# All weights of a transformer layer in one array with permuted rows, loaded by GpSimd's indirect transfers

## The chip, the cores and the metric

The kernel runs on the 8 NeuronCores of one Trainium2 chip. Each core has a matrix engine (TensorE, PE in the profile), a vector engine (VectorE, DVE), an activation engine (ScalarE, ACT), GpSimd (POOL), a sync engine (SyncE, SP) and 16 DMA engines that move data between HBM and the core's own memory, SBUF, which has 128 partitions. Every core works on 32 of the 256 tokens and reads its own copy of all the weights. The metric is the time on the device, in microseconds (us), of the slowest core.

## The reference

One encoder layer on x of 256 tokens by 2048 channels, in float32:

```
h = LN_emb(x)
[q_a|k_a|v_a|q_d|k_d|v_d] = h @ w_in
A = headwise_rms(DilatedMixture(q_a, k_a, v_a))            # 12 heads of 128
B = (1 - lambda_init) * headwise_rms(DiffAttn(q_d, k_d, v_d))   # 4 heads
h = LN1(alpha * h + [A || B] @ w_out)
h = LN2(alpha * h + PEER(h))
PEER: q = h @ w_query; scores against 2 x 128 sub-keys per head (8 heads);
      the 16 best of the 16 x 16 sums name 16 experts per head;
      y = sum over the 128 picks of gate * gelu(u_expert . h) * v_expert
```

`u` and `v` are tables of 16384 rows of 2048 float32 (8 KB a row).

## The kernel before

**Tiles.** The weights w_in, w_out and w_query are cut into 80 tiles of 128 rows by 2048 float32, 1 MB each: 4 of `w_k_rot`, 16 of `w_q`, 12 of `w_k`, 16 of `w_v`, 16 of `w_out`, 16 of `w_query`, used in this order (the first eight alternate between `w_k_rot` and `w_q`, and then `w_k` and `w_q` come in groups). In the code V0 is the number of the first `w_v` tile, O0 that of the first `w_out` tile and E0 that of the first `w_query` tile. They go through a ring of 16 slots in SBUF (`ring`, `SLOTS`). Tile n may be loaded when tile n-16 has been used; `wait_used` waits for that on the semaphores `k_used` and `w_used`, which the matmuls raise. Each slot has its own semaphore for "loaded" (`w_in`, `wait_tile`).

**Who issues what.** SyncE's queue holds, in order, the two halves of x, then all 80 tile loads (`load`, L351), with the sub-keys (`keysT`, L478) between the last `w_out` tile and the first `w_query` tile. Each load is a plain transfer: partition p receives row p of the tile, 8 KB. ScalarE's queue issues the small constants first (`cst`, `own_mask`, `head_row`). GpSimd's queue has four small powers to -0.5 for the norms (two at L493 for the embedding norm, one at L498 for the heads' norm, one at L500 for LN1), two fills of zeros (L496), and then 64 indirect transfers (L520, L516), each of which gives every partition one 8 KB row of `u` or `v` that the picks name; for the last of them there are two half-width ones. They land in 19 slots (`rows`): 3 that lie over `hT` and others, free by then, and the 16 slots of the weight ring.

**Order of the work.** TensorE: transposes of h (L1084), rotated keys (L1096) and the first queries (L1106) from the first eight tiles; then the attention scores by way of the keys' weights (L1174, L1059, L1207); the values by way of probs times h (L1273) and `w_v` (L1299); then `w_out` (L1053). LN1 follows on VectorE, with GpSimd's power L500 inside (L915 to L926). Then `w_query` (L1376) in two units of 8 tiles; each unit is followed by scores (L1394) and, on VectorE, by the choice of 16 experts (L969 to L1006), after which GpSimd may issue that unit's 16 gathers of `u`. VectorE multiplies each gathered `u` row with h (L1031, 32 times), TensorE adds up the `v` rows (L1410, 32 times), and LN2 and the store close the program. At the start VectorE makes three small constants (L700 to L703), then, for each half t of x, the statistics (L708 to L711), for which GpSimd computes the root (L493); ScalarE normalizes half 0 and VectorE half 1.

The line that loads a tile, which the change replaces:

```
return eng.dma_start(slot(tile)[:], source).then_inc(w_in[tile % SLOTS], 16)
```

Of the kernel before, what the change touches and what calls it, by code (L numbers as in the profile page):

```python
# [33 lines left out]
P = 128  # L34
# [55 lines left out]
SLOTS = 16  # L90

# [25 lines left out]
def core_order(core):  # L117

    return (np.arange(S) + OWN * core) % S

# [44 lines left out]
def encoder_layer(nc, x, constants, log_counts, w_k_rot, w_k, w_q, w_v, w_out, w_query, head_rows, ln_gains,  # L165
# [5 lines left out]
    def take(name, shape, dt=F32):  # L171
        size = 4 * int(np.prod(shape[1:]))
        t = nc.alloc_sbuf_tensor_at(name, shape, dt, offset=at[0])
        at[0] += size + -size % 32
        return t
# [22 lines left out]
    neg_max = take("neg_max", [P, BATCHES])  # L198
    emb_shift = take("emb_shift", [P, 1])
# [48 lines left out]
    head_row = over("head_row", [1, 4 * DH], SMALL + 6 * KB)  # L248
    own_mask = over("own_mask", [OWN, S], SMALL + 8 * KB)
# [49 lines left out]
    x_in = [sem(f"x_in{t}") for t in range(T)]  # L299
    const_in, mask_in, head_row_in, gain_rows_in, keys_in = (sem(n) for n in (  # L300
# [40 lines left out]
    def load(eng, tile):  # L341
        if tile < FRONT:
            i, j = divmod(tile, 2)
            source = w_k_rot[i] if j == 0 else w_q[i]
        elif tile < V0:
            g, j = divmod(tile - Q0, GROUP)
            source = w_q[g * QUERY_TILES + j] if j < QUERY_TILES else w_k[g * KEY_TILES + j - QUERY_TILES]
        else:
            source = next(array[tile - first] for array, first in (
                (w_query, E0), (w_out, O0), (w_v, V0)) if tile >= first)  # L350
        return eng.dma_start(slot(tile)[:], source).then_inc(w_in[tile % SLOTS], 16)  # L351

# [112 lines left out]
    with nc.Block() as block:  # L465

        @block.sync
        def _(sp):
# [3 lines left out]
            for tile in range(ALL_TILES):  # L472
                if tile >= SLOTS:
                    wait_used(sp, tile - SLOTS)
                load(sp, tile)
                if tile == O0 - 1 + SLOTS:

                    sp.dma_start(keysT[:], keys_t).then_inc(keys_in, 16)  # L478
# [6 lines left out]
        def _(pool):  # L485
# [3 lines left out]
            nc.gpsimd.memset(mhalf[:], -0.5).then_inc(fills, 1)  # L489
            pool.wait_ge(fills, 2)  # L490
# [4 lines left out]
            for zeros in (q_rest, q_rot):  # L495
                nc.gpsimd.memset(zeros[:], 0.0).then_inc(map_zeros, 1)  # L496
            pool.wait_ge(o_eps, 1)
# [993 lines left out]
```

## Time and profile before

| | |
|---|---|
| median of 3 runs | 474.83 us (474.38 to 475.43) |
| the profiled execution | 475.43 us |
| its span, first to last instruction, slowest core (7) | 473.6 us |
| spans of the 8 cores | 469.6 to 473.6 us |
| moved by DMA | 155.01 MB, mean 327 GB/s |
| busy: PE, DVE, ACT, POOL | 64%, 32%, 11%, 21% |

The span is the stretch that the trace covers; 1.8 us of the profiled execution's time lie around it. The profile cuts the span into 40 slices of 11.8 us and gives each engine's busy share in tenths; for the DMA engines it also gives the bytes moved, as GB/s. Times in the rows below are counted from the start of the span of core 7.

### The profile page before, as it was taken

The page shows a single profiled execution, that of the slowest core. Times are in us where ns is not written, and L with a number is a line of the kernel's source. Part 1 is how long each engine was busy: PE and PEld are TensorE (multiplying, and loading weights), DVE is VectorE, ACT ScalarE, POOL GpSimd, SP SyncE. Part 2 cuts the span into 40 slices and gives each one's busy share as a digit, 9 for nine tenths or more (in the row PEclk, how much of TensorE's full clock was granted, in tenths as well). Part 3 has the DMA queues.
Part 4 walks back from the last instruction along what each step waited for, and adds up shares of the span by engine and source line. Part 5 has one row for each costly group of instructions (what it writes and reads, how often), then busy time and mean ns, then how long its engine had stood idle before and what let it go on. Part 6 is the DMA issues. An engine that isn't in the chain of part 4 may idle for free.

```text
span 473.6 us, 6579 instructions; the slowest of 8 cores (469.6 to 473.6 us)
## 1 busy us (share of the span) xinstructions
PE 302.9 (64%) x2910; PEld 148.4 (31%) x2910; DVE 151.9 (32%) x319; ACT 54.3 (11%) x130; POOL 99.9 (21%) x79
## 2 busy tenths in 40 slices
PE   0899999899999999899777401000000466666683
PEld 0454347374577555442323100000000122222141
DVE  2400262422321111200107089998777100000003
ACT  1421212112121211210001010000000100000000
POOL 0100000000000000000001758889388322300000
PEclk9999999999999999978655555555555555555578
DMA  7999999999999999999999999999999999999991
GB/s 223 336 339 346 342 341 341 326 328 336 338 339 348 348 340 321 329 345 343 338 347 339 331 316 345 342 339 343 345 345 322 322 343 344 345 335 344 345 307 45
DMA packets 21855, 155.01 MB, mean 327 GB/s; under 512 B 2449, under 2 KB 2865, under 8 KB 3138
## 3 DMA queue, kind: packets, MB, share of 16 engines
q1 hardware_dynamic: 12096, 87.17, 54.4%
q0 software_dynamic: 9360, 67.11, 41.6%
q8 instruction: 23, 0.38, 0.3%
q10 hardware_dynamic: 370, 0.30, 0.3%
q14 instruction: 6, 0.05, 0.0%
HBM read 154.31 MB, written 0.26 MB: 326 GB/s over the span
## 4 chain that ended last, share of the span: by engine, by line
PE 48%; another core or an unknown queue 24%; DMA 7%; DVE 5%; ACT 1%; issue 1%; POOL 0%; DVEq 0%; ACTq 0%
PE bank L1410 12%; PE bank L1207 7%; DMA ring<-w_query 7%; PE bank L1273 6%; PE bank L1174 5%; PE bank L1053 3%; PE bank L1299 3%; PE bank L1106 3%; PE bank L1059 2%; PE bank L1376 2%; PE bank L1423 1%; PE bank L1338 1%; PE bank L1318 1%; PE bank L1214 0%
## 5 line engine op out<-in xcount | busy, mean ns | idle before, releaser
L1410 PE MATMUL bank<-rows,spread_coef 128*32 128x256 f32 x512 | 58.7, 603 | 116.7 <-DMA rows<-peer_v,pick_row 115.3
L1031 DVE CUSTOM_DVE_ANT_0 rows<-rows,x_rep 128x2048 f32<-128x2048 f32 x32 | 72.2, 2290 | 11.2 <-DMA rows<-peer_u,pick_row 11.2
L1410 PEld LDWEIGHTS bank<-rows,spread_coef 128*32 128x32 f32 x512 | 18.2, 152 | 156.2 <-DMA rows<-peer_v,pick_row 140.4
L520 POOL DMA_INDIRECT rows<-peer_v,pick_row x31 | 49.6, 1601 | 41.6 <-PE bank L1410 26.0
L520 POOL DMA_INDIRECT rows<-peer_u,pick_row x32 | 44.3, 1386 | 44.8 <-DVE pick_row L1006 36.8
L498 POOL TENSOR_TENSOR rms<-rms,mhalf 128x4 f32<-128x4 f32 x1 | 1.0, 1016 | 181.3 <-DVE rms L907 181.3
L934 DVE BATCH_NORM_STATS2 last_stats<-bank 128x6 f32<-128x256 f32 x2 | 0.9, 432 | 97.7 <-PE bank L1410 97.7
L1273 PE MATMUL bank<-probsT,h 128*128 128x512 f32 (+2 forms) x76 | 31.6, 545 | 0.0
L1376 PE MATMUL bank<-ring,h1T 128*32 128x256 f32 x256 | 23.6, 536 | 12.3 <-DMA ring<-w_query 9.1
L1096 PE MATMUL bank<-ring,hT 128*128 128x512 f32 x64 | 30.9, 626 | 0.3 <-ACT hT L543 0.3
L1207 PE MATMUL bank<-hT,qwT_even 128*128 128x256 f32 x96 | 25.8, 393 | 0.0
L1174 PE MATMUL bank<-ring,qT_rest 32*32 32x512 f32 x416 | 22.1, 600 | 1.2 <-ACT qT_rest L571 0.7
L1106 PE MATMUL bank<-ring,hT 128*32 128x128 f32 x512 | 18.1, 276 | 1.4 <-ACT qT_rot L576 1.4
L1207 PEld LDWEIGHTS bank<-hT,qwT_even 128*128 128x128 f32 x96 | 16.5, 190 | 7.1 <-issue 4.1
L1207 PE MATMUL bank<-hT,qwT_odd 128*128 128x256 f32 x64 | 18.2, 397 | 0.0
L1376 PEld LDWEIGHTS bank<-ring,h1T 128*32 128x32 f32 x256 | 10.1, 147 | 24.9 <-DMA ring<-w_query 12.4
L1299 PE MATMUL bank<-ring,zT 128*32 128x128 f32 x512 | 17.3, 276 | 0.9 <-ACT zT L543 0.8
L902 DVE TENSOR_SCALAR zT<-bank,cst 128x384 f32<-128x384 f32 x8 | 5.4, 677 | 36.7 <-PE bank L1273 36.7
L1299 PEld LDWEIGHTS bank<-ring,zT 128*32 128x32 f32 x512 | 13.1, 109 | 11.3 <-issue 11.2
L1096 PEld LDWEIGHTS bank<-ring,hT 128*128 128x128 f32 x64 | 12.0, 198 | 14.4 <-issue 13.7
L1053 PE MATMUL bank<-ring,mixT 128*32 128x512 f32 x128 | 15.9, 661 | 0.0
L1273 PEld LDWEIGHTS bank<-probsT,h 128*128 128x128 f32 x76 | 12.6, 189 | 10.4 <-issue 9.0
(196 smaller groups left out, 269.9 us busy)
## 6 DMA issues: line engine op xcount, KB each, us to landing
ring<-w_q SPq DMA_DIRECT2D x16, 1024.0 KB, 29.9
ring<-w_v SPq DMA_DIRECT2D x16, 1024.0 KB, 28.9
ring<-w_out SPq DMA_DIRECT2D x16, 1024.0 KB, 13.0
ring<-w_query SPq DMA_DIRECT2D x16, 1024.0 KB, 27.2
ring<-w_k SPq DMA_DIRECT2D x12, 1024.0 KB, 31.4
ring<-w_k_rot SPq DMA_DIRECT2D x4, 1024.0 KB, 21.1
h<-x SPq DMA_DIRECT2D x2, 1024.0 KB, 9.7
keysT<-keys_t SPq DMA_DIRECT2D x1, 1024.0 KB, 16.7
```

Of the source, the lines that this page charges most:

```text
L520: nc.gpsimd.indirect_dma_start(rows[g % ROW_SLOTS][:], None, peer_u if g < PICKS else peer_v, bass.IndirectOffsetOnAxis(pick_row[:, k:k + ...
L1031: nc.vector.tensor_tensor_reduce(u_rows[:], u_rows[:], x_rep[:], 1.0, 0.0, ALU.mult, ALU.add, pre[:, k:k + 1]).then_inc(dotted, 1)
L1053: ins = nc.tensor.matmul(out_bank[n * OWN:(n + 1) * OWN, :], stationary, tile[:, n * W:(n + 1) * W], start=start, stop=stop)
L1059: ins = nc.tensor.transpose(out_bank[:, i * P:(i + 1) * P], src[:, i * P:(i + 1) * P], ident)
L1096: ins = nc.tensor.matmul(bank[b][:], hT[:, kt, t * P:(t + 1) * P], rot_weights(kt), start=(kt == 0), stop=(kt == KT - 1))
L1106: ins = nc.tensor.matmul(query_bank(g)[n * OWN:(n + 1) * OWN, 0:DH], hT[:, kt, 0:OWN], slot(query_tile(g, kt))[:, c:c + DH], start=(kt == ...
L1174: ins = nc.tensor.matmul(bank[QW_BANKS[c]][n * OWN:(n + 1) * OWN, :], qT_rest[rows_r, b, n * OWN:(n + 1) * OWN], slot(key_tile(b, tile_of( ...
L1207: nc.tensor.matmul(score_bank(b), qwT(b)[:, kt, :], hT[:, kt, :], start=(kt == 0), stop=False)
L1273: ins = nc.tensor.matmul(z_bank(d)[:, columns], h[:, k, d * P:(d + 1) * P], probsT[:, k, columns], start=(k == 0), stop=(k == T - 1))
L1299: ins = nc.tensor.matmul(bank[b][n * OWN:(n + 1) * OWN, 0:DH], zT[:, kt, i * P + n * OWN:i * P + (n + 1) * OWN], slot(V0 + kt)[:, c:c + DH ...
L1376: ins = nc.tensor.matmul(bank[QUERY_BANK[u]][n * OWN:(n + 1) * OWN, 0:2 * P], h1T[:, i, n_of * OWN:(n_of + 1) * OWN], slot(tile)[:, c:c + ...
L1410: ins = nc.tensor.matmul(bank[V_BANKS[i]][n * OWN:(n + 1) * OWN, 0:HALF_W], spread_coef[:, k, :], rows[(PICKS + k) % ROW_SLOTS][:, c:c + H ...
```

## The change

The host puts the 80 tiles into one array `weights` of 10240 rows of 8 KB, tile after tile in order of use, and permutes the rows inside each tile: what partition p receives lies in row `dram_row(p)` of the tile. With e = 8 * (p // 64) + (p // 4) % 8 and j = 4 * (p // 32 % 2) + p % 4, `dram_row(p)` is 16 * j + e. If DMA engine e serves the eight partitions that have this e, and in order of p, then the 16 engines' j-th rows are 16 neighbours in HBM, 128 KB in one piece. Before, the j-th row of engine e was row 64 * (e // 8) + 4 * (e % 8) + 32 * (j // 4) + j % 4 of the tile.

A plain transfer from SyncE becomes an indirect one from GpSimd, whose row numbers lie in a new table `tile_rows` (128 x 80, uint32). The table is loaded as float32 by ScalarE's queue, ahead of its other constants, and VectorE converts it before anything else it does. GpSimd issues 4 loads (`EARLY`), then the two powers of the embedding norm and the fills, then the loads up to the last `w_out` tile but one, then the heads' power, then the other 17 loads, then the power of LN1 and the gathers as before. SyncE keeps x, `keysT` and half of the output.

```diff
+def dram_row(p):
+    return (p // 32 % 2 * 4 + p % 4) * 16 + p // 64 * 8 + p // 4 % 8
+def shape_rows():
+    return (np.arange(E0 + TILES)[None] * P + dram_row(np.arange(P))[:, None]).astype(np.float32)
...
-        return eng.dma_start(slot(tile)[:], source).then_inc(w_in[tile % SLOTS], 16)
+    def load(tile):
+        return nc.gpsimd.indirect_dma_start(
+            slot(tile)[:], None, weights, bass.IndirectOffsetOnAxis(tile_rows[:, tile:tile + 1], 0)
+            ).then_inc(w_in[tile % SLOTS], 16)
...
-            for tile in range(ALL_TILES):
-                if tile >= SLOTS:
-                    wait_used(sp, tile - SLOTS)
-                load(sp, tile)
-                if tile == O0 - 1 + SLOTS:
-
-                    sp.dma_start(keysT[:], keys_t).then_inc(keys_in, 16)
+            wait_used(sp, O0 - 1)
+            sp.dma_start(keysT[:], keys_t).then_inc(keys_in, 16)
...
+            def loads(first, last):
+                for tile in range(first, last):
+                    if tile >= SLOTS:
+                        wait_used(pool, tile - SLOTS)
+                    load(tile)
+
+            pool.wait_ge(rows_ready, 1)
+            loads(0, EARLY)
             pool.wait_ge(fills, 2)
             for t in range(T):
                 pool.wait_ge(emb_var, t + 1)
...
                 nc.gpsimd.memset(zeros[:], 0.0).then_inc(map_zeros, 1)
+            loads(EARLY, E0 - 1)
             pool.wait_ge(o_eps, 1)
             nc.gpsimd.tensor_tensor(rms[:, 1, :], rms[:, 0, :], mhalf[:, 0:PER], ALU.pow).then_inc(o_root, 1)
+            loads(E0 - 1, ALL_TILES)
             pool.wait_ge(wide_var, 1)
...
         def _(act):
+            act.dma_start(row_numbers[:], numbers).then_inc(numbers_in, 16)
             act.dma_start(cst[:], constants).then_inc(const_in, 16)
...
+            dve.wait_ge(numbers_in, 16)
+            nc.vector.tensor_copy(tile_rows[:], row_numbers[:]).then_inc(rows_ready, 1)
             dve.wait_ge(placed, 2)
```

GpSimd's queue at the start of the program, before. `mhalf` is the constant -0.5, `rstd` holds the variance and then the root, `q_rest` and `q_rot` take the zero fills, `rms` belongs to the heads' norm:

```order
L489 MEMSET mhalf 128x4
L493 TENSOR_TENSOR rstd<-rstd,mhalf 128x1 x2
L496 MEMSET q_rest 128x256
L496 MEMSET q_rot 128x256
L498 TENSOR_TENSOR rms<-rms,mhalf 128x4
```

The same place of the changed kernel, with the first tile loads in it:

```order
L490 MEMSET mhalf 128x4
L355 DMA ring_81<-weights,tile_rows 128x2048
L355 DMA ring_82<-weights,tile_rows 128x2048
L355 DMA ring_83<-weights,tile_rows 128x2048
L355 DMA ring_84<-weights,tile_rows 128x2048
L503 TENSOR_TENSOR rstd<-rstd,mhalf 128x1 x2
L506 MEMSET q_rest 128x256
L506 MEMSET q_rot 128x256
L355 DMA ring_85<-weights,tile_rows 128x2048
```

Four loads now stand ahead of the powers of the embedding norm, and the fifth stands behind the powers and the fills.

GpSimd's queue between the heads' norm and the first gather, before:

```order
L498 TENSOR_TENSOR rms<-rms,mhalf 128x4
L500 TENSOR_TENSOR rstd<-rstd,mhalf 128x1
L520 DMA rows_146<-peer_u,pick_row 128x2048
L520 DMA rows_147<-peer_u,pick_row 128x2048
L520 DMA rows_148<-peer_u,pick_row 128x2048
```

The end of the same stretch in the changed kernel (the rows are the last of the 16 `w_query` loads, LN1's power and the first gathers):

```order
L355 DMA ring_94<-weights,tile_rows 128x2048
L355 DMA ring_95<-weights,tile_rows 128x2048
L355 DMA ring_96<-weights,tile_rows 128x2048
L512 TENSOR_TENSOR rstd<-rstd,mhalf 128x1
L532 DMA rows_148<-peer_u,pick_row 128x2048
```

LN1's power now stands behind all 16 `w_query` loads, the last of which waits for the last `w_out` tile to be used.

## Rows read from the trace of the kernel before

**Rows 1.** The page: slices of the span, tenths busy, and GB/s.

```profile
PE   0899999899999999899777401000000466666683
...
DVE  2400262422321111200107089998777100000003
...
DMA  7999999999999999999999999999999999999991
GB/s 223 336 339 346 342 341 341 326 328 336 338 339 348 348 340 321 329 345 343 338 347 339 331 316 345 342 339 343 345 345 322 322 343 344 345 335 344 345 307 45
```

**Rows 2.** DMA view of 12 to 258 us: only weights and sub-keys.

```profile
DMA packets 11446, 83.33 MB, mean 339 GB/s; under 512 B 1281, under 2 KB 1281, under 8 KB 1297
q1 hardware_dynamic: 11392, 82.97, 99.3%
```

**Rows 3.** DMA view of 268 to 455 us: only gathers by GpSimd.

```profile
DMA packets 8673, 63.18 MB, mean 338 GB/s; under 512 B 965, under 2 KB 965, under 8 KB 965
q0 software_dynamic: 8667, 63.10, 98.7%
```

**Rows 4.** DMA view of 0 to 12 us: issues, count, KB each, median us to landing.

```profile
DMA packets 535, 2.67 MB, mean 223 GB/s; under 512 B 64, under 2 KB 224, under 8 KB 225
h<-x SPq DMA_DIRECT2D x2, 1024.0 KB, 9.7
cst<-constants ACTq DMA_DIRECT2D x1, 98.0 KB, 8.2
own_mask<-log_counts ACTq DMA_DIRECT2D x1, 32.0 KB, 8.7
```

**Rows 5.** Timeline of the start: us, length, engine, work [idle before].

```profile
0.75 0.42 ACTq L527 DMA_DIRECT2D cst<-constants  x1
11.94 0.57 POOL L493 TENSOR_TENSOR rstd<-rstd,mhalf 128x1 f32<-128x1 f32 x1 [10.47 <-DVE rstd L711]
...
19.28 4.98 PE L1096 MATMUL bank<-ring,hT 128*128 128x512 f32 x8 [0.33 <-ACT hT L543]
```

**Rows 6.** Timeline around the first gathers.

```profile
258.94 1.16 POOL L520 DMA_INDIRECT rows<-peer_u,pick_row  x1 [32.70 <-DVE pick_row L1006]
260.37 0.94 POOL L520 DMA_INDIRECT rows<-peer_u,pick_row  x1 [0.27 <-issue]
```

**Rows 7.** DMA view of 261.6 to 262 us: the gathers' first packets.

```profile
q0 software_dynamic: 4, 0.03, 39.7%
```

**Rows 8.** Groups of POOL's instructions, 282 to 350 us.

```profile
L520 POOL DMA_INDIRECT rows<-peer_u,pick_row x16 | 29.1, 1820 | 8.1 <-DVE pick_row L1006 4.1 <-issue 4.0
```

**Rows 9.** SyncE's tile issues, whole span (start, length).

```profile
92.36 42.09 SPq L351 DMA_DIRECT2D ring<-w_v  x16
156.33 44.01 SPq L351 DMA_DIRECT2D ring<-w_out  x16
200.38 0.44 SPq L478 DMA_DIRECT2D keysT<-keys_t  x1
208.87 28.03 SPq L351 DMA_DIRECT2D ring<-w_query  x16
```

**Rows 10.** DMA view of 150 to 158 us.

```profile
ring<-w_out SPq DMA_DIRECT2D x2, 1024.0 KB, 10.4
```

**Rows 11.** Chain of waits, 155 to 172 us: start, length, what.

```profile
159.84 1.01 PE bank L1299 x32
160.86 1.91 PE bank L1273 x4
162.77 1.01 PE bank L1299 x32
```

**Rows 12.** Timeline from the last w_out tile to the first picks.

```profile
207.75 15.90 PE L1053 MATMUL bank<-ring,mixT 128*32 128x512 f32 x128
...
225.47 0.15 DVE L921 TENSOR_SCALAR rstd<-meanvar 128x1 f32<-128x1 f32 x1
225.54 0.74 DVE L923 SCALAR_TENSOR_TENSOR h<-bank,meanvar,gains 128x512 f32<-128x512 f32 x1
225.70 0.55 POOL L500 TENSOR_TENSOR rstd<-rstd,mhalf 128x1 f32<-128x1 f32 x1 [26.64 <-DVE rstd L921]
...
228.95 8.25 PE L1376 MATMUL bank<-ring,h1T 128*32 128x256 f32 x96 [0.68 <-ACT h1T L659]
...
241.61 1.94 PE L1376 MATMUL bank<-ring,h1T 128*32 128x256 f32 x16 [1.79 <-DMA ring<-w_query]
...
267.87 1.93 PE L1376 MATMUL bank<-ring,h1T 128*32 128x256 f32 x16 [3.31 <-DMA ring<-w_query]
```

More of the change, by code:

```diff
@@ L90 @@
 SLOTS = 16
+EARLY = 4
 C_ROPE = 0
@@ L162, in done, with encoder_layer @@
         self.eng.wait_ge(self.sem, self.step(ins))
-def encoder_layer(nc, x, constants, log_counts, w_k_rot, w_k, w_q, w_v, w_out, w_query, head_rows, ln_gains,
+def encoder_layer(nc, x, constants, numbers, log_counts, weights, head_rows, ln_gains,
                   keys_t, peer_u, peer_v, out):
@@ L198, in encoder_layer @@
     neg_max = take("neg_max", [P, BATCHES])
+    tile_rows = take("tile_rows", [P, E0 + TILES], U32)
     emb_shift = take("emb_shift", [P, 1])
@@ L248, in encoder_layer @@
     head_row = over("head_row", [1, 4 * DH], SMALL + 6 * KB)
+    row_numbers = over("row_numbers", [P, E0 + TILES], SMALL + 2 * KB)
     own_mask = over("own_mask", [OWN, S], SMALL + 8 * KB)
@@ L299, in encoder_layer @@
     x_in = [sem(f"x_in{t}") for t in range(T)]
+    numbers_in, rows_ready = sem("numbers_in"), sem("rows_ready")
     const_in, mask_in, head_row_in, gain_rows_in, keys_in = (sem(n) for n in (
@@ L339, in encoder_layer @@
     final_done, stored = sem("final_done"), sem("stored")
[L341 to L350, printed above, removed]
-        return eng.dma_start(slot(tile)[:], source).then_inc(w_in[tile % SLOTS], 16)
+    def load(tile):
+        return nc.gpsimd.indirect_dma_start(
+            slot(tile)[:], None, weights, bass.IndirectOffsetOnAxis(tile_rows[:, tile:tile + 1], 0)
+            ).then_inc(w_in[tile % SLOTS], 16)
     def slot(tile):
@@ L1476 @@
     }
+    parts = {name: shared.pop(name) for name in ("w_k_rot", "w_k", "w_q", "w_v", "w_out", "w_query")}
+    in_order = [parts["w_k_rot" if j == 0 else "w_q"][i] for i in range(ROT_TILES) for j in range(2)]
+    for g in range(GROUPS):
+        if g > 0:
+            in_order += list(parts["w_q"][g * QUERY_TILES:(g + 1) * QUERY_TILES])
+        in_order += list(parts["w_k"][g * KEY_TILES:(g + 1) * KEY_TILES])
+    for name in ("w_v", "w_out", "w_query"):
+        in_order += list(parts[name])
+    weights = np.empty((E0 + TILES, P, D), np.float32)
+    weights[:, dram_row(np.arange(P))] = np.stack(in_order)
+    shared["weights"] = weights.reshape(-1, D)
+    shared["numbers"] = shape_rows()
     tokens = np.asarray(x)[0]
@@ L1482 @@
     nc = _bacc.Bacc("TRN2", target_bir_lowering=False, num_devices=1)
-    order = ["x", "constants", "log_counts", "w_k_rot", "w_k", "w_q", "w_v", "w_out", "w_query", "head_rows", "ln_gains",
+    order = ["x", "constants", "numbers", "log_counts", "weights", "head_rows", "ln_gains",
              "keys_t", "peer_u", "peer_v"]
```

## The prediction

> **What bounds the kernel now.** I read the slices of the whole span first [rows 1]. The DMA line stands at 9 tenths or more in every slice but the first and the last, while PE falls from 9 to 0 after the middle and DVE is busy only in parts. The DMA engines are thus the one resource that is never free. TensorE is as full as they are until slice 17, so in the front half two things run level and the ring of 16 slots ties them together. Next I read the rates: 339 GB/s while only weights move [rows 2], 338 GB/s while only gathers move [rows 3]. 155.01 MB at 339 GB/s are 457 us of the 473.6 us span; the rest is a start without transfers, a slow first 12 us at 223 GB/s [rows 4] and the norm and store behind the last gather. So the time is: when the weights start, plus bytes over rate, plus the tail, as long as the queue never runs dry. It has three thin places. At 156.33 us the first w_out tile is issued after 22 us without an issue (the last w_v tile left at 92.36 + 42.09 = 134.45) [rows 9], and it lands in only 10.4 us [rows 10]. At 208.87 us the w_query tiles start, 8 us after the sub-keys [rows 9]. At 258.94 us the first gather is issued [rows 6], while TensorE still waits for the last w_query tile until 267.87 [rows 12].
>
> **Start: the table of row numbers.** Before, SyncE queued the weights right behind x, so they flowed without a hole. Now they wait for the numbers. ScalarE's first transfer of before was issued at 0.75 us and took 8.2 us to land, between the packets of x [rows 4, 5]; the numbers take its place: 8.95 us. VectorE's conversion of 128 x 80 words costs about 0.2 us, an estimate between its 0.15 us for one column and 0.74 us for 512 [rows 12]; 9.2 us. GpSimd's first gather was issued at 258.94 us and its queue shows 4 packets in the stretch from 261.6 us on [rows 6, 7], 2.7 us later. So the first weight arrives at 9.2 + 2.7 = 11.9 us. Until 12 us there moved 2.67 MB before [rows 4]; now x (2.10), constants and mask (0.13) and numbers (0.04), 2.27 MB. The missing 0.40 MB at 339 GB/s cost 1.2 us, less 0.1 us for what flows after 11.9: **+1.1 us**, and nothing hides it, since the DMA engines set the end. Bounds: if the numbers landed at 6 us the weights would meet the tail of x and the cost is 0; if at 11 us, 3 us.
>
> **Start: GpSimd's powers.** Four loads now stand ahead of the power at L493. A gather holds GpSimd 0.94 us plus 0.27 us to the next [rows 6], so they last until 9.2 + 4 x 1.21 = 14.0 us, where the power ran at 11.94 [rows 5]. VectorE waits for it before the second half of x, ScalarE before it normalizes the first; the first matmul with weights moves from 19.28 [rows 5] to some 21.4 us, +2.1 us for all of TensorE's front half. The cost is nothing as long as the queue stays filled. At 156 us a load on an idle queue would land after 2.7 us plus 3.1 us (1.05 MB at 339 GB/s) = 5.8 us from GpSimd, against 10.4 [rows 10]: 4.6 us of cover. TensorE takes 2.1 of them, the late start of the weights gives 1.1 back; 3.6 us remain. If the cover were gone, each further us of TensorE's delay would cost one. The fifth load comes behind the second power at about 18.5 us, when the four early ones last until 11.9 + 4 x 3.1 = 24.3: no hole.
>
> **Steady state: the issue itself.** A tile needs 3.1 us of DMA, GpSimd 1.21 us to issue it; beside a busy VectorE 1820 ns plus a gap of 0.25 us [rows 8], still under 3.1. The queue of GpSimd has nothing else to do in that time: L498 stands behind loads whose slots are free by then. The sub-keys, alone on SyncE, come no later. Cost 0.
>
> **LN1's power.** It ran at 225.70 us [rows 12] and now stands behind all 16 w_query loads. These can start at 208.87 [rows 9] and last 16 x 1.21 = 19.4 us, to 228.3: +2.6 us for h1, on top of what TensorE's delay brings. In the queue behind it are the gathers, and VectorE, TensorE and ScalarE wait for h1. TensorE then starts w_query at about 231.5 or, with its own 2.1 us, 233.6 in place of 228.95. But it waited for the tiles anyhow: the eighth began at 241.61 after a wait [rows 12]. Six tiles take 8.25 us, so eight take 11 and end at 244.6 instead of 243.5: picks 1.1 us later. The first gather's packets came at 261.6, some 5 us ahead of the end of the weights (267.87 less the last matmuls and landing); 1.1 us is covered. Cost 0.
>
> **The rate.** This term decides the case, and the trace has no row of 16 engines reading neighbours. The nearest rows are the two patterns it has. Weights: 4 rows in a piece per engine, engines 32 KB apart, 339 GB/s. Gathers: every 8 KB row anywhere in a 128 MB table, through the very kind of transfer the change brings, 338 GB/s. If neighbourhood at 8 KB and above mattered, the scattered reads should be worse; they are within 0.3%. I take **0** for the rate. Bounds: the best slices show 348 GB/s, the worst among the weights 321 [rows 1]; over the 247 us of weights that is 247 x (1 - 339/348) = -6.4 us and 247 x (339/321 - 1) = +14 us at the far end; I use a third of the latter, +5 us, since no row holds such a rate for long.
>
> The page HBM Reference of the Trainium skill (Specifications) says that the two cores of a pair share an HBM and get about 358 GB/s each when both stream. Rows 2 and 3 stay 5% below that; at the page's figure the weights would take an estimated 13 us less, were the queue never dry.
>
> **Sum.** 475.43 us of the profiled execution + 1.1 = 476.5. The median of the runs lies 0.6 us under that execution, so 475.9 us.
>
> **Rivals.** *Neighbours are faster.* For: both cores of a pair ask for more than they get; the mean swings between 321 and 348 in slices whose DMA share is the same 9 [rows 1], so packets wait for something outside the engines, and 16 engines with distinct row numbers modulo 16 spread evenly over whatever that is. Against: the scattered rows. Price: at 346 GB/s, 247 x 2% = 5 us less 1.1 = -3.9, 471 us; at 348, -5.3 us. More is hard to get: up to 156 us TensorE sets the pace, and only the 3.6 us of cover can be used; from there it frees a w_v slot every 2.9 us (159.84 to 162.77) [rows 11], which alone allows 358 GB/s. The floor of this case is 468.5 us.
>
> *Neighbours collide.* Sixteen engines in one stretch of 128 KB crowd the same part of HBM. It decides as soon as the rate in the weights falls by 0.3% below 339. Price: 247 us x 1 to 2% = 2.5 to 5 us, plus 1.1: 478.5 to 481 us.
>
> *GpSimd is late.* The 16 w_query loads take 1820 + 250 ns each, as beside L1031, not 1.21 us: 33 us, LN1's power at 242, h1 at 245, the eight tiles done at 256, picks 15 us later at 271.5 and packets at 274, when the weights ended at 267: +7 us, 483 us. It decides from 1.6 us a load on. Against: VectorE is idle in that stretch (0 and 1 tenths) [rows 1], and L1031 was what ran beside the slow ones.
>
> *The change doesn't do what it says.* If GpSimd's transfers give the engines other partitions, or the engines drift apart by several rows, no neighbours are read together. The time is then that of the sum, 475.9 us, since 0 is the rate term there already. The page DMA: Bandwidth & Descriptors of the Trainium skill (The descriptor swizzle) gives just the assignment that `dram_row` uses; no row here can show it.
>
> **How the numbers follow.** The rate stays and the start costs 1.1 us: 0.40 (475.9, from 474.8 to 478). Faster by neighbours: 0.35. Collision: 0.12. GpSimd late: 0.07. Not what it says: 0.06, as the first. About 0.2% (0.95 us) is what a measurement of this kernel can tell from no change; the first case lies on that edge, at +1.1, so its 0.40 and the last 0.06 split into 0.02 faster, 0.23 within, 0.21 slower. Of the 0.35, 0.34 is faster and 0.01 within. Together: faster 0.36, same 0.24, slower 0.40. The range runs from 468.5, the floor of the faster case, to 481: about 0.15 is left out.
>
> **What would show it.** The changed profile should have a hole or a low rate up to 12 us and the first weights at about 11.9 us; L503 at about 14 us; the first weight matmul near 21.4; a rate of 337 to 341 GB/s from 14 to 258 us; landing times near 156 us of 8 us or more; LN1's power at about 228 to 230; the first gather at 259 to 261, before the last w_query tile lands. Wrong would be: a weights rate off 339 by over 1%, a DMA slice under 9 in the middle, or a gather that is issued after the queue has run dry.

## The result and the profile after

| | before | after |
|---|---|---|
| executions | 474.38 to 475.43 us | 481.76 and 483.5 us |
| ratio | | 1.0162 (95%: 1.0144 to 1.0179) |
| the profiled execution | 475.43 us | 481.76 us |
| its span, slowest core | 473.6 us (core 7) | 480.0 us (core 3) |
| median span of cores 0 to 3, 4 to 7 | 471.5, 471.5 us | 478.9, 473.4 us |

The changed kernel is 1.6% slower, about 482.6 us. The forecast was 475.9 us with a range up to 481, so it was wrong; of its cases only the rival "GpSimd is late" (0.07) had a time beyond that. (Two more executions, 497.63 and 508.03 us, had two cores each that were disturbed for over 15 us; ratios here leave such executions out.)

The page of the profile after answers to [rows 1]; its last two lines are a queue and a group of instructions:

```profile
PE   0759989999999899989567701100000466566684
PEclk9998999999999999978757755555555555555578
DMA  7999999999999399999999999999999999999993
GB/s 243 318 332 334 348 349 335 343 328 319 352 343 352 118 316 337 336 345 323 311 331 352 343 333 342 345 323 341 347 341 332 339 339 333 333 334 338 341 330 122
...
q0 software_dynamic: 20880, 151.00, 92.8%
...
L355 POOL DMA_INDIRECT ring<-weights,tile_rows x80 | 75.5, 944 | 157.5 <-PE bank L1314 46.8
```

The DMA line has what the prediction named as the sign of its failure: a slice in the middle that is not 9, the 14th of 12.0 us each (156 to 168 us), with 118 GB/s. PE shows trouble earlier: 7 and 5 in the second and third slice (12 to 36 us), where it had 8 and 9. All 80 loads cost GpSimd 944 ns each. The view of all cores says where the loss is:

```profile
core 3: 480.0 us, clock 0.758
...
core 7: 473.5 us, clock 0.762
die 0 (median of its cores): 478.9 us, clock 0.764
die 1 (median of its cores): 473.4 us, clock 0.763
```

Cores 4 to 7 lost 1.9 us against their median of before, cores 0 to 3 lost 7.4. The program is the same on all eight. So the loss has two parts, and the second is one that a half of the chip has and the other has not.

**The rate** is not it. On core 3, over 12 to 258 us, the view of the DMA engines shows the dry stretch but the same pace beside it:

```profile
GB/s 316 318 306 360 338 334 354 334 344 346 336 342 348 344 330 317 326 342 342 342 352 330 352 325 36 228 308 328 338 348 329 340 350 328 316 312 316 342 318 354
DMA packets 10965, 79.77 MB, mean 324 GB/s; under 512 B 1232, under 2 KB 1233, under 8 KB 1249
```

On core 4, from 14 to 140 us, where nothing runs dry, the same view reads:

```profile
DMA packets 5813, 42.46 MB, mean 337 GB/s; under 512 B 640, under 2 KB 640, under 8 KB 640
```

That is 339 GB/s of before [rows 2] within 0.6%. The page HBM Reference of the Trainium skill (Specifications) gives some 358 GB/s to a core whose neighbour streams too; with rows in the old order or in the new one, neither kernel holds that over the 126 us and more of these views.

**The dry stretch.** Busy time by stretch on core 3 after, with the granted clock, the DMA share and GB/s as the last three columns:

```profile
156.00:162.00 6.00, 5.55 (x22) 3.56 (x21) 1.24 (x5) 0.87 (x3) 0.00 (x0) 1.00 0.59 203
162.00:168.00 6.00, 5.24 (x81) 3.82 (x80) 1.00 (x2) 2.04 (x4) 1.78 (x2) 1.00 0.17 31
```

The same stretches of the kernel before, core 7:

```profile
156.00:162.00 6.00, 6.00 (x87) 3.51 (x78) 1.00 (x2) 1.02 (x2) 0.00 (x0) 1.00 0.99 356
162.00:168.00 6.00, 6.00 (x73) 2.98 (x72) 0.99 (x2) 1.02 (x2) 0.00 (x0) 1.00 0.99 337
```

The 16 engines stood still for (0.41 + 0.83) x 6 = 7.4 us on core 3 (3.4 to 7.5 us on cores 0 to 3, at most 1.2 us on cores 4 to 7). Since the DMA engines set the end, that is most of the loss. Why they stood still, the timeline of core 3 says:

```profile
144.26 0.94 POOL L355 DMA_INDIRECT ring<-weights,tile_rows  x1 [0.27 <-issue]
165.42 0.94 POOL L355 DMA_INDIRECT ring<-weights,tile_rows  x1 [20.23 <-PE bank L1314]
```

After the last `w_v` tile GpSimd waited 20.23 us for TensorE's first product of `w_v` (L1314), and issued at 165.42 what SyncE had issued at 156.33 [rows 9]. TensorE's stages, first matmul of each, show that it was late from the start:

| first matmul | before, core 7 | after, core 3 | after, core 6 |
|---|---|---|---|
| first weights (L1096, now L1111) | 19.28 | 20.19 | 19.8 |
| first scores (L1174, now L1189) | 57.99 | 65.14 | 59.1 |
| `w_v` (L1299, now L1314) | 155.20 | 164.05 | 156.25 |

Core 6 is the least late of its half. Over all cores, `w_v` starts at 162.0 to 165.2 us on cores 0 to 3 and at 156.3 to 158.6 us on cores 4 to 7. From the first weights to the first scores TensorE needs 42.3 to 45.1 us on cores 0 to 3, 39.3 to 39.6 on cores 4 to 7, and 38.2 to 39.2 before.

Of the 8.9 us on core 3, 0.9 are there at the start, 6.2 come between 20 and 65 us, and 1.7 later. What happened in the 6.2 stands in the timeline of core 3 in the middle of the burst of twelve loads:

```profile
29.86 0.60 PE L1099 MATMUL bank<-made,h 128*128 128x128 f32 x3
...
31.13 0.94 POOL L355 DMA_INDIRECT ring<-weights,tile_rows  x1 [0.27 <-issue]
...
32.38 0.27 PE L1099 MATMUL bank<-made,h 128*128 128x128 f32 x1 [1.93 <-issue]
34.60 2.07 ACT L556 ACTIVATE hT<-bank,cst 128x256 f32<-128x256 f32 x4 [13.54 <-remote]
...
35.67 1.08 PE L1121 MATMUL bank<-ring,hT 128*32 128x128 f32 x16 [3.02 <-ACT hT L556]
35.83 0.93 POOL L355 DMA_INDIRECT ring<-weights,tile_rows  x1 [3.76 <-remote]
```

TensorE stood 1.93 us in the middle of four matmuls of one kind ("issue": nothing that the profile shows was waited for; "remote" in the lines: released by another core or by a queue that the profile does not know), ScalarE answered two microseconds late, TensorE stood 3.02 us more for it, and GpSimd itself paused for 3.76 us between two loads. Then the clock follows (same view by stretch, core 3 after; the third column from the right is the granted clock):

```profile
32.00:36.00 4.00, 0.59 (x9) 0.31 (x12) 0.00 (x0) 1.37 (x3) 0.24 (x2) 0.92 1.02 369
36.00:39.00 3.00, 3.00 (x19) 1.44 (x12) 0.00 (x0) 0.67 (x2) 1.70 (x2) 0.53 1.01 341
```

TensorE was nearly idle from 32 to 36 us and then was granted the lower level (1.2 GHz) for 3.4 us, where it does half the work: another 1.7 us. 1.93 + 3.02 + 1.7 = 6.7, against the 6.2 that are missing. Before, the clock stays at its upper level until about 190 us. Cores 0 and 1 show the same dip (6.8 and 3.4 us); core 2 has a row of gaps of 0.4 to 1.1 us on TensorE and no dip; cores 4 to 7 show neither a gap nor a dip, and went through the same loads at one per 1.24 us.

**What came as predicted.** At the start of core 3:

```profile
7.46 0.20 DVE L713 CAST tile_rows<-row_numbers 128x80 uint32<-128x80 f32 x1 [7.46 <-DMA row_numbers<-numbers]
...
7.95 1.22 POOL L355 DMA_INDIRECT ring<-weights,tile_rows  x1 [6.50 <-DVE tile_rows L713]
...
12.85 0.58 POOL L503 TENSOR_TENSOR rstd<-rstd,mhalf 128x1 f32<-128x1 f32 x1
```

The numbers were there at 7.46 us, 1.5 earlier than I had them, and the power ran at 12.85 instead of the forecast 14.0 (before: 11.94 [rows 5]). Core 3 is early in this: over the eight cores the first load starts at 7.34 to 9.74 us (forecast 9.2) and the power at 12.4 to 14.6. In GpSimd's part behind `w_out`, on core 4:

```profile
231.59 0.93 POOL L355 DMA_INDIRECT ring<-weights,tile_rows  x1 [0.30 <-issue]
232.53 0.60 POOL L512 TENSOR_TENSOR rstd<-rstd,mhalf 128x1 f32<-128x1 f32 x1
...
259.88 0.99 POOL L532 DMA_INDIRECT rows<-peer_u,pick_row  x1 [26.75 <-DVE pick_row L1021]
```

LN1's power had stood behind the sixteen loads and came late, but the first gather at 259.88 met a queue that was still full: from 252 to 276 us the DMA engines of this core are idle for 0.2 us.

### The profile page after: what moved, and what is told of

It reads as the page before. It is cut to its first block, busy times and chain, and to the rows that moved or that the text cites. A ratio compares the mean times of both kernels' runs of the same rounds, so it can differ in the third digit from the quotient of the medians.

```text
span 480.0 us, 6581 instructions; the slowest of 8 cores (470.5 to 480.0 us)
## 1 busy us (share of the span) xinstructions
PE 302.0 (63%) x2910; PEld 149.9 (31%) x2910; DVE 150.5 (31%) x320; ACT 54.3 (11%) x130; POOL 175.2 (37%) x159
## 4 chain that ended last, share of the span: by engine, by line
PE 42%; POOL 15%; DMA 10%; another core or an unknown queue 10%; DVE 4%; issue 3%; ACT 2%; DVEq 0%; ACTq 0%
POOL rows L532 14%; DMA rows<-peer_v,pick_row 10%; PE bank L1222 7%; PE bank L1288 6%; PE bank L1425 5%; PE bank L1189 5%; PE bank L1068 3%; PE bank L1314 3%; PE bank L1121 3%; PE bank L1391 2%; PE bank L1074 2%; PE bank L1438 1%; POOL ring L355 1%; PE bank L1353 1%
## 5 line engine op out<-in xcount | busy, mean ns | idle before, releaser
L355 POOL DMA_INDIRECT ring<-weights,tile_rows x80 | 75.5, 944 | 157.5 <-PE bank L1314 46.8
L1046 DVE CUSTOM_DVE_ANT_0 rows<-rows,x_rep 128x2048 f32<-128x2048 f32 x32 | 71.0, 2282 | 0.0
L532 POOL DMA_INDIRECT rows<-peer_u,pick_row x32 | 46.3, 1446 | 51.4 <-DVE pick_row L1021 43.3
L532 POOL DMA_INDIRECT rows<-peer_v,pick_row x31 | 47.4, 1528 | 25.7 <-PE bank L1425 20.0
L1111 PE MATMUL bank<-ring,hT 128*128 128x512 f32 x64 | 31.4, 635 | 0.3 <-ACT hT L556 0.3
L1391 PE MATMUL bank<-ring,h1T 128*32 128x256 f32 x256 | 21.7, 513 | 4.5 <-ACT x_rep L687 2.5
L1189 PE MATMUL bank<-ring,qT_rest 32*32 32x512 f32 x416 | 22.4, 599 | 1.5 <-ACT qT_rest L584 0.7
L1121 PE MATMUL bank<-ring,hT 128*32 128x128 f32 x512 | 19.5, 281 | 4.6 <-ACT hT L556 3.0
L1314 PE MATMUL bank<-ring,zT 128*32 128x128 f32 x512 | 17.3, 276 | 0.9 <-ACT zT L556 0.8
L1121 PEld LDWEIGHTS bank<-ring,hT 128*32 128x32 f32 x512 | 13.4, 111 | 12.3 <-issue 6.3
L1111 PEld LDWEIGHTS bank<-ring,hT 128*128 128x128 f32 x64 | 12.3, 204 | 14.7 <-issue 14.0
L1314 PEld LDWEIGHTS bank<-ring,zT 128*32 128x32 f32 x512 | 13.1, 109 | 11.3 <-issue 11.2
```

The lines of the kernel that those rows point to most:

```text
L355: return nc.gpsimd.indirect_dma_start(slot(tile)[:], None, weights, bass.IndirectOffsetOnAxis(tile_rows[:, tile:tile + 1], 0)).then_inc(w_ ...
L532: nc.gpsimd.indirect_dma_start(rows[g % ROW_SLOTS][:], None, peer_u if g < PICKS else peer_v, bass.IndirectOffsetOnAxis(pick_row[:, k:k + ...
L1046: nc.vector.tensor_tensor_reduce(u_rows[:], u_rows[:], x_rep[:], 1.0, 0.0, ALU.mult, ALU.add, pre[:, k:k + 1]).then_inc(dotted, 1)
L1111: ins = nc.tensor.matmul(bank[b][:], hT[:, kt, t * P:(t + 1) * P], rot_weights(kt), start=(kt == 0), stop=(kt == KT - 1))
L1121: ins = nc.tensor.matmul(query_bank(g)[n * OWN:(n + 1) * OWN, 0:DH], hT[:, kt, 0:OWN], slot(query_tile(g, kt))[:, c:c + DH], start=(kt == ...
L1189: ins = nc.tensor.matmul(bank[QW_BANKS[c]][n * OWN:(n + 1) * OWN, :], qT_rest[rows_r, b, n * OWN:(n + 1) * OWN], slot(key_tile(b, tile_of( ...
```

## The experiments

The theory after the result: a burst of twelve indirect loads stalls all engines of cores 0 to 3, TensorE is some 9 us late, the cover at 156 us is smaller than that, and the queue runs dry. The rivals: the row order; the late start; LN1's power; the lateness is harmless and something else costs; any 80 loads on GpSimd's queue do it. "V" is the first product of `w_v` below. The runs were spread over several chips, on which the kernel before took about 475 to 476.6 us, so each ratio is to the kernel before on the same chip.

**Row order** (`rows_plain`).

```diff
 def dram_row(p):
-    return (p // 32 % 2 * 4 + p % 4) * 16 + p // 64 * 8 + p // 4 % 8
+    return p
```

> The changed kernel with the rows of each tile in their natural order (dram_row(p) = p, on the host and in the table), all else the same: GpSimd still issues 80 indirect loads. The changed kernel took 481.8 and 483.5 us undisturbed, its rate among the weights was 337 to 339 GB/s as before. Theory 1 (the row order does nothing; the loss is TensorE's late front half, caused by who issues the loads): 481 to 484 us, the same rate, the same stall of 3 to 6 us on cores 0 to 3 near 30 us. Rival (neighbouring reads crowd HBM or delay the first tiles): the stall and the loss go, about 476 us.

1.0199 (1.0174 to 1.0224), with the stall and the dry queue on cores 0 to 3 (V 159 to 175 us, against 156 to 159 on the others). The row order is not what costs, and it gives nothing that shows: on cores 4 to 7, from 14 to 140 us, the weights flow at 333 to 337 GB/s, against 337 to 339 with permuted rows. The time is above the 481 to 484 us expected. Core 3, the slowest of the profiled execution, stood a second time at 71 us (1.61 us) and then had the lower clock for another 10.2 us.

**First 16 tiles from SyncE** (`sp_first16`).

```diff
+            for tile in range(SLOTS):
+                sp.dma_start(slot(tile)[:], weights[tile * P:(tile + 1) * P, :]).then_inc(w_first[tile], 16)
...
-            loads(0, EARLY)
...
-            loads(EARLY, E0 - 1)
+            loads(SLOTS, E0 - 1)
```

> The changed kernel, but the first 16 tiles are plain loads on SyncE's queue from natural rows, right behind x; GpSimd loads the other 64 with permuted rows. It takes away the late start, the 4 loads ahead of the powers and the burst of 12 loads at 18 to 33 us at once. Theory 1 (the whole loss is in the first 40 us): 474 to 476 us, TensorE's w_v stage starts near 155 us on every core as before, no dry queue near 160 us. Rival (GpSimd's loads cost in the steady state too, by latency or by rate): 478 us or more, with w_v tiles still late.

1.0138 (1.0109 to 1.0166). The stall at 30 us was gone, but a new wait took its place: from about 50 us on tiles of two queues share the engines, and TensorE waits 2.2 us at 58 us and 2.9 us at 83 us for a weight tile, a wait that the kernel before does not have. V came to 157 to 163 us and the queue ran dry on both halves of the chip. So this run changes two things, and decides nothing on the burst.

**The burst, paced** (`paced`), and with it three variants: rows in order (`paced_plain`), the first four tiles from SyncE (`paced_sp4`), and LN1's power ahead of the last 8 `w_query` loads (`paced_pow8`).

```diff
-            loads(EARLY, E0 - 1)
+            for tile in range(EARLY, SLOTS):
+                if tile > EARLY:
+                    pool.wait_ge(h_copied, tile - EARLY)
+                load(tile)
+            loads(SLOTS, E0 - 1)
```

> The changed kernel with the 12 loads that follow the zero fills no longer back to back: each waits for one more hT column copy of ScalarE (a pace of about one per 2.3 us, still faster than the 3.1 us that a tile takes to move). The late start and the 4 loads ahead of the powers stay. Theory 1a (the burst of GpSimd's descriptor work makes all engines of cores 0 to 3 stall near 30 us): the stall goes, TensorE's w_v stage starts at 157 to 158 us on all cores, 476 to 477 us. Rival (the stall comes from something else, such as the loads' traffic or an instruction fetch at that place): unchanged, 481 to 484 us.

> The paced kernel (ratio to before 1.0081, interval 1.0052 to 1.0109) with the rows of each tile in their natural order. Theory 1 (the row order does nothing): ratio 1.006 to 1.010, the same rate within 1%. Rival (neighbouring rows are read faster, hidden so far by the stall): slower than the paced kernel by over 0.5%, a ratio of 1.013 or more; or, if neighbours collide, below 1.003.

> The paced kernel, but the first 4 tiles are plain loads on SyncE's queue from natural rows; GpSimd's first load is the fifth tile. It takes away the late first weight and the 4 loads ahead of the powers. By the prediction's terms that is 1.1 us off the start and 1 to 2 us off TensorE's front half: ratio 1.004 to 1.006 to before, powers of the embedding norm at 12 and 15.7 us, w_v stage at 156 to 157 us. Rival (the start's terms are hidden; the paced kernel loses elsewhere): 1.008 as it is.

> The paced kernel with LN1's power ahead of the last 8 w_query loads instead of behind all 16. The power should run within 2 us of VectorE's variance instead of 3 to 6 us late, and h1 comes as much earlier. By the prediction (that delay is covered by the w_query tiles): no change, ratio 1.006 to 1.010. Rival (the delay of h1 costs on cores 0 to 3, where the loads' burst is slow too): 1.5 to 3 us less, ratio 1.002 to 1.005.

1.0081 (1.0052 to 1.0109), and the variants 1.0075, 1.0080 and 1.0098, all with intervals that overlap. Pacing alone takes back half of the loss, less than expected: no gap at 30 us, no dip of the clock there, V at 155 to 160 us. The row order, the start of the weights and the place of LN1's power change nothing that shows; with the power moved, `w_query` started at 227 to 238 us in place of 230 to 244 and the time stayed. These three terms of the prediction, cost 0, +1.1 (bounds from 0) and 0, are thus within what can be told. In the profiled execution of each variant one or two of cores 0 to 3 still show a stretch of 10.2 us at the lower clock from about 62 us on, and are the slowest. The profiled execution of `paced` itself has no such stretch on any core.

**Transfers added to the kernel before** (`burst_before`): twelve indirect transfers of 64 bytes a partition, which nobody waits for, behind the zero fills; and the same, paced by `h_copied` (`burst_before_paced`).

```diff
+            pool.wait_ge(probe_ready, 1)
+            for i in range(12):
+                nc.gpsimd.indirect_dma_start(probe[:, i * 16:(i + 1) * 16], None, peer_u.rearrange("e (h c) -> (e h) c", c=16),
+                    bass.IndirectOffsetOnAxis(probe_row[:, 0:1], 0)).then_inc(probe_in, 16)
```

> The kernel before, weights on SyncE's queue as ever, with 12 extra indirect transfers of 64-byte rows issued by GpSimd back to back behind the zero fills (about 17 to 31 us), into a scratch tile nobody reads. They move 0.1 MB in all. Theory 1a (the burst of GpSimd's descriptor work by itself makes engines of cores 0 to 3 stall): TensorE stalls by 3 to 6 us near 30 us, its w_v stage starts at 158 to 161 us there, and the time is 477 to 481 us. Rival (the burst is harmless, it takes the big tiles or the late start): 474.5 to 475.5 us as before.

> The kernel before with the same 12 extra indirect transfers as burst_before, but each after the first waits for one more activation of the turned hidden state, so that they do not stand back to back. Theory (the burst of indirect transfers is what stalls cores 0 to 3): no gap of 2 us or more on TensorE at 29 to 36 us, no dip of the granted clock before 60 us, V stage at 154 to 158 on all cores, 475.5 to 478. Rival (12 indirect transfers anywhere in the front half do it, or the extra ones cost by their number): 479 to 482.5 as in burst_before, with the gaps at another time.

The first measured 1.0108 (1.0076 to 1.0140). Timeline of its core 2:

```profile
31.00 0.94 POOL L502 DMA_INDIRECT probe<-peer_u,probe_row  x1 [0.30 <-issue]
...
33.29 0.56 PE L1114 MATMUL bank<-ring,hT 128*32 128x128 f32 x4 [2.53 <-issue]
```

The stall stands there in the old kernel, on cores 0 to 3 alone, with V at 159 to 164 us against 154 to 157 on the others, and with the clock's dips. Paced, the stall and the dips are gone on every core (V 153.5 to 157.6), as the theory had it, but the time is 1.0121 (1.0094 to 1.0149), as the rival had it. (The two ran on different chips.) The reason is in the new kernel's own rows. Its last `w_query` tile is late:

```profile
272.24 1.94 PE L1386 MATMUL bank<-ring,h1T 128*32 128x256 f32 x16 [2.31 <-DMA ring<-w_query]
```

Before it stands at 267.87 [rows 12]. From 12 to 100 us the added transfers took 1.8% of the engines' time, 1.6 us, and the first gather came at 263 to 266 us, when the queue had already run dry (5.6 us idle on core 3 from 150 us to 270 us). Cores 4 to 7 of `burst_before`, which have no stall, pay it too: up to 4.7 us idle from 252 to 276 us. Why 1.6 us of packets make the tile 4.4 us late is open. So this pair shows the stall, and not its price: the added transfers have one of their own.

**Lateness alone.** The kernel before with 8 or 22 more zero fills ahead of the first power; no transfer is moved (`late_before3`, `late_before8`).

```diff
+            pool.wait_ge(emb_var, 1)
+            for i in range(22):
+                if i > 0:
+                    pool.wait_ge(held, i)
+                nc.gpsimd.memset(q_rest[:], 0.0).then_inc(held, 1)
+            pool.wait_ge(held, 22)
```

> The kernel before, with 8 more zero fills of q_rest on GpSimd between the first variance and the first LN0 power, so that TensorE's front half starts later and nothing else changes (no transfer is issued by GpSimd; all weights stay on SyncE's queue). One fill took about 0.32 us in the trace of before, so the first rotary product should move from 19.3 to about 22 us. The prediction's cover (4.6 us at 156 us) says that a lateness of up to that costs nothing: V stage at about 157, the queue full through 160, time within 0.2% of before (474.9 to 476.5). Rival, that any lateness of TensorE reaches the end: 477.5 to 478.

> The same with 22 more zero fills, so that the front half is about 7 to 8 us late, which is what cores 0 to 3 showed in the changed kernel at the first product of w_v. If that lateness alone makes the loss (cover of 4.6 us exceeded, queue dry near 160 us for about 3 us), then every core has a dry stretch of 2 to 4 us and the time is 477.5 to 480. If the lateness were not the cause (the gathers' or w_query's own issue were), the time stays within 1 us of before.

1.0015 (1.0002 to 1.0029) and 1.0121 (1.0095 to 1.0147). The second by stretch, core 1:

```profile
156.00:162.00 6.00, 5.54 (x22) 3.56 (x21) 1.24 (x5) 0.87 (x3) 0.00 (x0) 1.00 0.60 213
162.00:168.00 6.00, 5.25 (x81) 3.85 (x80) 0.99 (x2) 2.04 (x4) 0.00 (x0) 1.00 0.27 68
```

That is the picture of core 3 after, in a kernel that has no load on GpSimd: V at 164.08, SyncE's first `w_out` tile at 165.21, and 6.8 us dry. Lateness alone makes such a loss, and a larger one than I expected: 4.6 to 7.1 us dry over the eight cores in place of 2 to 4. `late_before3` was to keep the queue full, and its cores are up to 2.0 us dry.

**Events alone** (`ticks_before`): is it the density of instructions and semaphore events on GpSimd that stalls the others?

```diff
+            for i in range(160):
+                nc.gpsimd.memset(probe[:, i:i + 1], 0.0).then_inc(ticks, 1)
```

> The kernel before, with 160 one-column zero fills on GpSimd in a row behind the two zero fills at about 18 us, each raising a semaphore; no transfer is added and nobody waits for them. It asks whether the stall of the engines on cores 0 to 3 comes from the density of recorded instructions and semaphore events on GpSimd's side in that stretch, and not from the transfers. If so: gaps of 1 to 4 us on TensorE at 25 to 36 us on some of cores 0 to 3 with nothing waited for, fewer semaphore records there than on cores 4 to 7 by over 100, and 478 to 482 us. If the indirect transfers themselves do it (my reading so far): no such gap on any core, w_v's first product at 153 to 156, within 1 us of before.

1.0079 (1.0053 to 1.0106), and neither expectation holds. There was no stall on any core. But the 160 fills, 33 ns each, ran beside VectorE's normalization and slowed it, here on core 2:

```profile
16.19 8.15 DVE L723 TENSOR_SCALAR h<-h,meanvar,rstd 128x256 f32<-128x256 f32 x8 [0.67 <-POOL rstd L495]
...
16.60 5.34 POOL L500 MEMSET probe<- 128x1 f32 x160
```

In `late_before8` those 8 instructions take 2.87 us. TensorE became 5 us late on all cores, and the run is one more point of the curve of lateness:

| slowest core of | V | late by | DMA engines idle, 156 to 168 us | span |
|---|---|---|---|---|
| before | 155.2 | 0 | 0.1 | 473.6 |
| `late_before3` | 159.5 | 4.3 | 2.0 | 475.8 |
| `ticks_before` | 161.7 | 6.5 | 4.0 | 477.7 |
| `late_before8` | 164.1 | 8.9 | 6.8 | 481.1 |
| after | 164.05 | 8.9 | 7.4 | 480.0 |

The idle time is the lateness less 1.5 to 2.5 us. That is the cover that was there, on the slowest cores. (Against the same 155.2, the other cores of `late_before8` have up to about 3.5.)

**Direct transfers.** The same queue and the same order, rows in order, but plain transfers; first without the wait for the table (`swdge_plain`), then with it (`direct_waits`).

```diff
-        return nc.gpsimd.indirect_dma_start(
-            slot(tile)[:], None, weights, bass.IndirectOffsetOnAxis(tile_rows[:, tile:tile + 1], 0)
-            ).then_inc(w_in[tile % SLOTS], 16)
+        return nc.gpsimd.dma_start(slot(tile)[:], weights[tile * P:(tile + 1) * P, :]).then_inc(w_in[tile % SLOTS], 16)
```

> GpSimd issues all 80 loads as in the changed kernel and at the same places, but as direct transfers of natural rows, with no table to wait for. The burst of 12 loads at about 17 to 31 us stays. If the burst of GpSimd's descriptor work does it, whatever names the rows: the stall on cores 0 to 3 stays, 479 to 483 us. Rival (it is the reading of indices, indirect descriptors alone): no stall, 474.5 to 477 us. The first weight should arrive by 5 us instead of 10 to 12.

> GpSimd issues all weight loads as direct transfers of rows in order, waiting first for the row table as the changed kernel does, so that they start where the indirect ones start. Theory (only the indirect form stalls cores 0 to 3; a direct load costs GpSimd 0.55 us in place of 0.94): no gap above 1.5 us on TensorE at 29 to 36 us on any core, granted clock at its upper level until about 190 us, V stage at 156 to 159, 476 to 478.5. Rival (any 80 loads on GpSimd's queue cost this): as the changed kernel, 481 to 483, with V at 162 to 165 on cores 0 to 3.

The first took 479.08 and 479.93 us, against about 476 for the kernel before on that chip. That is within the range of the theory, yet it has no stall; but its loads start beside x, x lands in 11.3 us instead of 9.7 [rows 4], and TensorE starts at 21 to 24 us. The second is level with the kernel before: 1.0008 (0.9991 to 1.0025), all spans 470.5 to 473.5 us, V at 153 to 157. GpSimd's rows on its core 3:

```profile
9.54 2.34 POOL L355 DMA_DIRECT2D ring<-weights  x4 [8.08 <-DVE tile_rows L711]
...
17.51 6.80 POOL L355 DMA_DIRECT2D ring<-weights  x12
```

The burst is denser here (12 loads in 6.8 us, not in 14.5) and stalls nobody. Against `rows_plain` (1.0199) this kernel differs in one thing, the form of the transfer. But the two ran on different chips, and the next pair, on one chip, settles that the form is the cause.

**The burst against the rest.** Rows in order; the first 16 loads direct and the other 64 indirect (`direct_first16`), and the reverse (`indirect_first16`).

```diff
     def load(tile):
+        if tile < 16:
+            return nc.gpsimd.indirect_dma_start(
...
         return nc.gpsimd.dma_start(slot(tile)[:], weights[tile * P:(tile + 1) * P, :]).then_inc(w_in[tile % SLOTS], 16)
```

> All weight loads from GpSimd, rows in order; the first 16 (4 early, 12 in the burst) as direct transfers, the 64 that follow as indirect ones. Theory (the burst of indirect loads at 18 to 32 us makes nearly all of the loss): no stall at 30 us, w_v's first product by 158 to 160 on all cores, 476 to 478. Rival (the indirect loads of the rest also cost, as in the kernel whose burst was paced): a dip of the granted clock at about 62 us on some core of 0 to 3 in some executions and a late w_query stage (240 in place of 229 us), 478.5 to 481.

> The reverse: the first 16 loads indirect, the 64 that follow direct, rows in order. Theory (the burst makes the loss): the stall at 30 to 36 us and a dip of the granted clock on cores 0 to 3, w_v's first product at 161 to 165 there, the queue dry for 3 to 7 us near 160, 480 to 484. Rival (the later 64 make most of it): 476 to 478.5.

1.0039 (1.0016 to 1.0063) and 1.0103 (1.0079 to 1.0128). With the first sixteen direct, no core has a stall at 30 us. With them indirect, cores 0 to 3 have it (V 159.8 to 164.5 us, 2.5 to 4.6 us dry from 156 to 168 us), here core 0:

```profile
36.95 1.08 PE L1123 MATMUL bank<-ring,hT 128*32 128x128 f32 x16 [3.29 <-ACT hT L558]
```

So the form of the transfer is the cause of the stall, and the first sixteen loads make the larger part of the loss, the other 64 the smaller. One piece of the smaller part shows on core 2 of `direct_first16`, the slowest of its execution:

```profile
59.17 1.09 PE L1191 MATMUL bank<-ring,qT_rest 32*32 32x512 f32 x16 [0.73 <-ACT qT_rest L586]
61.28 3.03 PE L1191 MATMUL bank<-ring,qT_rest 32*32 32x512 f32 x24 [1.01 <-PE bank L1191]
...
61.00:66.00 5.00, 4.52 (x40) 0.64 (x48) 2.49 (x9) 0.00 (x0) 0.00 (x0) 0.55 0.98 316
66.00:71.00 5.00, 5.00 (x40) 3.49 (x32) 1.40 (x3) 1.66 (x3) 0.00 (x0) 0.50 1.02 372
```

The clock is at the lower level for 10.2 us; V comes at 162.69. The gap of 0.73 us ahead of it is in the kernel before too (at 57.99 us); the gap of 1.01 us is not, and follows GpSimd's two loads at 58.50 and 59.74 us. The variants of `paced` have the same dip, `paced` has not, and core 1 here has a gap of 1.11 us at the same place without a dip. The profile of the kernel before has no dip there. The dip is not all: from the first scores to V, cores 0 to 3 of `paced` need 98.6 to 99.9 us without any dip, where all cores of `direct_waits` need 97.2 to 98.4. What stands in those 1 to 2 us is not shown.

## Why the prediction was wrong

- **The rate, 0: right.** 337 to 339 GB/s on cores 4 to 7, and with rows in order at most 1% less. The two rivals on neighbours, 0.47 of the chances together, did not come to pass. Which engine reads which row no run shows.
- **Start, +1.1 us: right within its bounds.** The first load left at 7.34 to 9.74 us, depending on the core (forecast 9.2). `direct_waits`, which has the table's wait too, ends at 1.0008, with an interval up to 1.0025, so the late start costs no more than about 1.2 us.
- **GpSimd's powers, TensorE +2.1 us: right for the four early loads.** On cores 4 to 7 V came 1.1 to 3.4 us after the 155.20 of before.
- **The issue itself, cost 0: the step that failed.** On cores 0 to 3 V came 6.8 to 10.0 us late. The prediction let the twelve loads behind the power, and all later ones, cost nothing, because they needed only GpSimd's own time. In fact TensorE, ScalarE and GpSimd all stalled in the twelve, 5 us on core 3, and the lower clock took 1.7 us more. I costed an operation on the engine that issues it, and never asked what it does to the others. `indirect_first16` prices the first sixteen loads at 1.0%, the lateness by the four early ones included. The 64 later loads cost 0.4% (`direct_first16`), though GpSimd had the time for them, 0.94 us each.
- **The cover, 4.6 us at 156 us: mis-sized.** Measured 1.5 to 2.5 us on the slowest cores. The 4.6 came from the landing time of two tiles; why that held less than the sum made of it is not shown. The sentence on what happens beyond it was right: each further us of TensorE's delay costs about one (4.6 us from `late_before3` to `late_before8` cost 1.06%, 5.0 us).
- **LN1's power, 0: right in cost, small in delay on half of the cores.** It came 7 us late on core 4 (232.53 against 225.70 [rows 12]), more than the 2.6 forecast because TensorE was late too. From the first product of `w_out` to that of `w_query`, cores 4 to 7 need 2.5 to 3.1 us more than the 21.2 us of before, as forecast, and cores 0 to 3 need 6.3 to 6.5 more. It cost nothing that shows: moving it forward gained nothing (`paced_pow8`).
- **The rival "GpSimd is late"** had 483 us, near the result, and even a power at 242 us, which core 3 shows (241.93). Its mechanism is not what happened: the loads took 1.21 us each, not 2.07, but for three pauses (1.03, 1.31 and 2.38 us on core 3), and the power was late mostly because everything ahead of it was, some 10 of its 16 us. A number that fits is no proof of the path to it.

What stays open is how an indirect transfer stalls the other engines. It needs a row of them (spread out, they do it less), it is not the count of instructions or semaphore events (`ticks_before`), not the bytes (64 bytes a partition suffice), and not GpSimd's queue (direct loads don't). It strikes one half of the chip only, and there the trace also misses records of semaphore events: after has about 3160 of them on each of cores 0 to 3 and 3385 on cores 4 to 7. The kernel before misses some 50 on cores 0 to 3 from 250 to 300 us (273 to 290, against 328 to 340 on the others), where its own indirect gathers begin.

Which half it is can depend on the chip. On the chip of `direct_waits` those 50 are missing on cores 4 to 7 (283 to 292, against 334 to 345), and no kernel with indirect loads in a row at the start ran there. All runs with the stall were on other chips, each with cores 0 to 3 as the half that misses records. That is a second reason to rest the verdict on the form upon `direct_first16` and `indirect_first16`, which shared a chip.

The page NOTIFIC — the notification-queue block of the Trainium skill (7.1 Overflow: three behaviours, one of which stalls the engine) says that the block which writes such records can, in one of its modes, hold an engine back. Missing records beside the stalls may go with that, and then the stall would belong in part to the recording; all times here come from recorded executions, and no run tells it apart.

## What to carry to other kernels

Read a transfer's price on all engines and all cores, not only on the queue that issues it: a dozen indirect transfers of GpSimd in a row cost TensorE 3 to 6 us on half of the cores, the lower clock included, while direct ones from the same queue cost nothing that shows. Where two engines run level and a ring couples them, measure the cover by delaying one (with a few useless fills) before believing a landing time. And when a loss sits on some cores only, sort the cores first; the same program on the others is the control. Runs that are to be compared core by core belong on one chip.

## What the runs showed that was not expected

- In every run where they stand in a row at 18 to 33 us, indirect transfers stall the other engines on cores 0 to 3 alone (gaps of up to 3.7 us on TensorE at 29 to 38 us), direct ones on none. A direct load costs GpSimd 0.55 us, an indirect one of 128 rows 0.94.
- A stall can be followed by 3.4, 6.8 or 10.2 us at the lower clock, so that a gap costs more than its length. It need not be: core 2 of after has gaps of up to 1.10 us and core 1 of `direct_first16` one of 1.11 us, without a dip.
- One-column fills on GpSimd at 33 ns each make VectorE's eight 256-column instructions take 8.15 us instead of 2.87.
- Tiles on two queues get in each other's way: with the first 16 on SyncE, TensorE waited 2.2 and 2.9 us for tiles in the front half, where the kernel before has no such wait.
- Sixteen engines on neighbouring rows, on rows in order, or on scattered rows read at 333 to 339 GB/s; at 8 KB a row the order makes a difference of 1% at most here.
